# SwiGLU product rows at 1296 or 1284 bytes, one sublayer multiplied backward, and the last input's rows at 1296 bytes

### What is the reference?

```python
def swiglu(x, w_gate, w_up, w_down):
    return (jax.nn.silu(x @ w_gate) * (x @ w_up)) @ w_down      # 1024 -> 2816 -> 1024

for i in range(DEPTH):                                          # DEPTH = 2
    y = swiglu(rms_norm(h, g[0]), ffn_w_gate[i, 0], ffn_w_up[i, 0], ffn_w_down[i, 0])
    h = h + 0.5 * rms_norm(y, g[1])
    u = rms_norm(h, g[2])
    y = mixer_ab(u, ...) if i % 2 == 0 else mixer_cd(u, ...)
    h = h + rms_norm(y, g[3])
    y = swiglu(rms_norm(h, g[4]), ffn_w_gate[i, 1], ffn_w_up[i, 1], ffn_w_down[i, 1])
    h = h + 0.5 * rms_norm(y, g[5])
return h[:, N_META:]
```

### What was edited?

The rows of `hid` get a distance of their own in each SwiGLU sublayer: 324 elements (1296 bytes) for f = 0 and 1, 321 (1284 bytes) for f = 2, 320 as before for f = 3. For f = 1 the down projection takes the columns of its moving operand and of its output in reverse order, last token first; the stored result is the same. The input rows of the last sublayer get 1296 bytes and lose their shift of 192 bytes, so that they begin where those of the others begin; the mixer's output before its out projection (`mixed`) keeps the old place, shift and distance. Tile sizes, waits, and all counts stay as they were.

```diff
+HID_ROW = (324, 324, 321, ROW)
+U_ROW = (ROW, ROW, ROW, ROW, ROW, 324)
+BACKWARD = (False, True, False, False)
...
-        u_room = sb("u_room", [2, KD, ROW], F32R)
-
-        def parts(name, rows_, where, shift):
-
-            both = at(name, [P, 2 * rows_ * ROW], F32R, where)[:, :].rearrange("p (z k c) -> p z k c", z=2, c=ROW)
+        u_room = sb("u_room", [2, KD, max(U_ROW)], F32R)
+
+        def parts(name, rows_, where, shift, row=ROW):
+
+            both = at(name, [P, 2 * rows_ * row], F32R, where)[:, :].rearrange("p (z k c) -> p z k c", z=2, c=row)
             cols = slice(shift // 4, shift // 4 + T)
             return both[:, 0, :, cols], both[:, 1, :, cols]
 
-        inputs = [parts(f"u_{k}", KD, u_place, shift) for k, shift in enumerate(U_AT)]
-        mixed_hi, mixed_lo = inputs[-1]
+        inputs = [parts(f"u_{k}", KD, u_place, shift, row) for k, (shift, row) in enumerate(zip((0, 0, 0, 0, 0, 0), U_ROW))]
+        mixed_hi, mixed_lo = parts("mixed", KD, u_place, U_AT[-1])
...
-        hid_end = hid_place + 2 * KF * ROW * 4
-        hidden = [parts(f"hid_{f}", KF, hid_place, shift) for f, shift in enumerate(HID_AT)]
+        hid_end = hid_place + 2 * KF * max(HID_ROW) * 4
+        hidden = [parts(f"hid_{f}", KF, hid_place, shift, row) for f, (shift, row) in enumerate(zip(HID_AT, HID_ROW))]
...
-            def tile(n, m, bank, rhs_hi, rhs_lo, first=True, last=True, tok=slice(0, T)):
+            def tile(n, m, bank, rhs_hi, rhs_lo, first=True, last=True, tok=slice(0, T), backward=False):
...
                 o = ps[:, bank, tok]
+                if backward:
+                    o, rhs_hi, rhs_lo = o[:, ::-1], rhs_hi[:, :, ::-1], rhs_lo[:, :, ::-1]
...
                             tiles(b + 2 * NPAIR + NT * blk + t, 2 * blk, hid_hi[:, k0:k1, :], hid_lo[:, k0:k1, :],
-                                  first=t == 0, last=t == NT - 1, final=blk == NBLK - 1 and t == NT - 1, tok=tokens(k))
+                                  first=t == 0, last=t == NT - 1, final=blk == NBLK - 1 and t == NT - 1, tok=tokens(k),
+                                  backward=BACKWARD[f])
```

More of the change, by code:

```diff
@@ L1824, in tiles @@
             def tiles(n, bank, rhs_hi, rhs_lo, first=True, last=True, final=False, between=None,
-                      tok=slice(0, T)):
+                      tok=slice(0, T), backward=False):
                 for m in range(2):
-                    ins = tile(n, m, bank + m, rhs_hi, rhs_lo, first, last, tok)
+                    ins = tile(n, m, bank + m, rhs_hi, rhs_lo, first, last, tok, backward)
                     if final and m == 0:
```

### What did one profiled run look like?

One profiled execution on the slowest core, in us unless ns is written; L12 is line 12 of the kernel. 1 busy time (PEld: TensorE's weight loads), 2 busy tenths in 40 slices (PEclk: granted clock), 3 DMA queues, 4 the chain that ended last, 5 costly groups with the idle time before them and its releaser, 6 DMA issues.

```text
span 1081.8 us, 19375 instructions
## 1 busy us (share of the span) xinstructions
PE 1069.1 (99%) x8599; PEld 1040.2 (96%) x8599; DVE 704.9 (65%) x780; ACT 545.2 (50%) x635; POOL 1.6 (0%) x13
## 2 busy tenths in 40 slices
PE   9999999999999999999999999999999999999997
PEld 8999999999999999999999999999999899999986
DVE  6755654488997777665547765564488868766552
ACT  5644443477555765433545634334465766544441
POOL 0000000000000000000000000000000000000000
PEclk9999999999999999999999999999999999999999
DMA  9656556858751445655553655455643344666451
GB/s 316 198 186 189 185 169 165 162 117 193 149 167 45 154 143 172 191 164 176 176 188 119 207 183 182 160 180 181 195 142 117 117 134 161 194 192 212 160 175 40
DMA packets 173072, 180.02 MB, mean 166 GB/s; under 512 B 7508, under 2 KB 165804, under 8 KB 172988
## 3 DMA queue, kind: packets, MB, share of 16 engines
q1 hardware_dynamic: 172668, 177.66, 54.3%
q10 hardware_dynamic: 320, 1.11, 0.3%
HBM read 177.05 MB, written 1.71 MB: 165 GB/s over the span
## 4 chain that ended last, share of the span: by engine, by line
PE 88%; DVE 6%; ACT 2%; DMA 2%; issue 1%; SPq 0%; DVEq 0%; ACTq 0%
PE ps L1819 23%; PE ps L1821 23%; PE ps L1820 23%; PE ps L1925 5%; PE ps L1908 2%; PE ps L1910 2%; PE ps L1909 2%; PE ps L1856 2%; PE ps L1892 1%; PE ps L1853 1%; PE ps L1857 1%; PE ps L2050 1%; DMA a_dram<-dN 1%; DVE w_lo L1195 1%; ACT w_hi L733 1%
## 5 line engine op out<-in xcount | busy, mean ns | idle before, releaser
L1819 PE MATMUL ps<-u,w_hi 128*128 128x272 f32 (+1 forms) x1648 | 472.4, 287 | 1.4 <-DVE w_lo L1195 1.0
L1821 PE MATMUL ps<-u,w_hi 128*128 128x272 f32 (+1 forms) x1648 | 468.5, 284 | 0.0
L1820 PE MATMUL ps<-u,w_lo 128*128 128x272 f32 x1296 | 371.4, 287 | 0.0
L1195 DVE TENSOR_TENSOR w_lo<-raw,w_hi 128x2048 fp32r<-128x2048 f32 (+1 forms) x129 | 285.7, 2237 | 80.2 <-ACT w_hi L733 80.2
L1819 PEld LDWEIGHTS ps<-u,w_hi 128*128 128x128 f32 x1648 | 310.2, 188 | 3.5 <-ACT yT L862 1.2
L1821 PEld LDWEIGHTS ps<-u,w_hi 128*128 128x128 f32 x1648 | 310.2, 188 | 0.0
L733 ACT ACTIVATE w_hi<-raw 128x2048 fp32r<-128x2048 f32 (+1 forms) x129 | 240.2, 1871 | 124.6 <-PE ps L1821 122.9
L1820 PEld LDWEIGHTS ps<-u,w_lo 128*128 128x128 f32 x1296 | 244.1, 188 | 0.3
L1821 PE MATMUL ps<-hid,w_hi 128*128 128x272 f32 x528 | 151.3, 287 | 0.0
L1819 PE MATMUL ps<-hid,w_hi 128*128 128x272 f32 x528 | 151.3, 286 | 0.0
L1820 PE MATMUL ps<-hid,w_lo 128*128 128x272 f32 x528 | 151.3, 286 | 0.0
(11 more groups left out here) (353 smaller groups left out, 1182.4 us busy)
## 6 DMA issues: line engine op xcount, KB each, us to landing
raw<-ffn_w_up SPq DMA_DIRECT2D x33, 1024.0 KB, 5.4
raw<-ffn_w_gate SPq DMA_DIRECT2D x32, 1024.0 KB, 5.4
raw<-ffn_w_down SPq DMA_DIRECT2D x24, 896.0 KB, 5.0
raw<-ab_w_in SPq DMA_DIRECT2D x16, 1024.0 KB, 14.0
raw<-ffn_w_down SPq DMA_DIRECT2D x12, 1024.0 KB, 5.1
raw_far<-ffn_w_gate SPq DMA_DIRECT2D x11, 1024.0 KB, 5.1
raw_far<-ffn_w_up SPq DMA_DIRECT2D x11, 1024.0 KB, 5.3
raw<-cd_w_in SPq DMA_DIRECT2D x9, 1024.0 KB, 5.5
```

Of the source, the lines that this page charges most:

```text
L1195: dve.tensor_tensor(dst, src, w_hi[:, n % NW, 0:rows(n) * CB].bitcast(F32), ALU.subtract)\
L1819: pe.matmul(o, wh, rhs_hi[:, kk, tok], start=first and kk == 0, stop=False)
L1820: pe.matmul(o, wl, rhs_hi[:, kk, tok], start=False, stop=False)
L1821: ins = pe.matmul(o, wh, rhs_lo[:, kk, tok], start=False, stop=last and kk == rows(n) - 1)
```

### How fast was the old version?

| | before |
|---|---|
| median time | 1083.66 us (2 runs, 1083.39 to 1083.93) |
| span of the profiled execution | 1081.8 us |
| mean granted TensorE clock | 0.999 of full speed |
| TensorE matmul busy | 1069.1 us (99%), 8599 matmuls |
| TensorE weight load busy | 1040.2 us (96%) |
| VectorE busy | 704.9 us (65%) |
| ScalarE busy | 545.2 us (50%) |
| DMA | 180.02 MB, 166 GB/s |

### What was expected?

TensorE was taken as the bound; up to 6 us gained in three down projections and up to 4 us lost in the last sublayer were expected to sum near zero: 1083 us, 1075 to 1094 in 8 of 10 cases.

### Faster or slower?

The edit cost 0.84% of the run time.

| | before | after |
|---|---|---|
| median time | 1083.66 us | 1092.64 us (2 runs, 1092.27 to 1093.01) |
| ratio to before | | 1.0084, 95% interval 1.0054 to 1.0113 |
| span of the profiled execution | 1081.8 us | 1090.5 us |
| mean granted TensorE clock | 0.999 | 0.999 |

What follows compares the result with a forecast made beforehand.

Steps and rivals of the forecast that it cites:

- gain of up to 6 us: Three down projections: if the place of a row made 10 cycles (4 ns) a matmul, they would gain up to 6 us.
- The bound: Whole kernel: TensorE is busy for 99% of the span, so only the pace of one matmul can change the time.
- 25 cycles over the columns: Third SwiGLU sublayer's down projection: 297 cycles a matmul of 272 columns, against 15 over 256 columns in the last sublayer.
- The loss in the last sublayer: Last sublayer, put back to no shift: 1056 matmuls would lose 4 ns each, 4 us as a bound.
- those 10 cycles: Surplus over columns, third sublayer's down projection against last sublayer: 10 cycles (4 ns) a matmul, perhaps from row place or column count.
- Rows off a 16-byte multiple: Third sublayer: rows beginning off a 16-byte multiple could cost some cycles a matmul, 1 to 3 us.
- Backward: Backward sublayer's down projection: falling order at half pace would double its 65.3 us, about 1149 us; with milder forms 11%.

### Why was the prediction wrong?

The kernel became 9.0 us slower (1092.64 against 1083.66 us) where 1083 us, gains and losses near zero together, was forecast. 1092.64 lies inside the 1075 to 1094 us given, but the sum was wrong: it set a gain of up to 6 us in three down projections against a loss of up to 4 us in the last sublayer, and all four stretches lost.

- **The main cause.** The pace of a stretch of matmuls depends on where the moving rows begin in SBUF relative to the weights that are loaded beside them, modulo 256 bytes. The kernel before had the best relation of those tried in each of the four stretches: 296.0 cycles from one matmul to the next at 272 columns, 272.1 at 256 columns. The change left it in four stretches and lost 5.4 us in the last sublayer's gate and up projections and 0.9, 1.1 and 1.7 us in the three down projections, of which the mixer behind the first gave 0.4 us back. What shows it: with only the rows of the last sublayer moved by 64 bytes its matmuls took 285.9 cycles. With its weights moved by 64 bytes as well they were back at 272.0, and a down projection whose rows had moved along went from 300.9 back to 296.0, while the stretches whose rows stayed went from 296.0 to 304.0, and the kernel took 1101.02 us.
- **The bound was right.** The prediction held that TensorE is the bound, that no count changes and that only the pace can move the time. TensorE's busy time rose by 9.4 us with 8599 matmuls before and after, and the writes by VectorE and ScalarE kept their 715 and 640 ns.
- **The step that failed.** The prediction set 25 cycles over the columns (272 columns) against 15 (256 columns, input shifted by 192 bytes), allowed that the difference may come from the place of a row, and so gave the down projections up to 6 us to gain and the last sublayer 4 us to lose. But the last sublayer also reads from token 16 on, 64 bytes further, and 64 + 192 + 64 is 64 modulo 256 again: both stretches had their rows at the same place, and the comparison held nothing on the place of a row. With rows at one place and one distance, the surplus is 24 cycles at 272 columns and 16 at 256; why it differs no run shows. In place of a gain of up to 6 us the down projections lost 3.7 us: 296.0 cycles became 300.1 (1296 bytes), 301.0 (1296 bytes, backward) and 303.6 (1284 bytes).
- **The loss in the last sublayer** was named, but as the return of those 10 cycles, 4 us at most. It measured 13 cycles a matmul, 5.4 us. Taking the shift away alone cost 5.5 us in that stretch (114.7 against 109.2 us) and putting the rows 1296 bytes apart alone 4.9 us (114.1 us), so each was enough to leave the good relation, and both together cost no more.
- **Rows off a 16-byte multiple** were allowed 1 to 3 us in the third sublayer with 1284 bytes; that stage lost 1.7 us. The size fits, but the reason is not borne out: with all rows shifted by 16 bytes, a multiple of 16, a down projection took 304.0 cycles, the same as with all shifted by 4. The loss comes without leaving the 16-byte multiple, so the size came out right by luck.
- **Backward** had been given as the way to 1149 us. Alone, with rows as before, it took 300.0 cycles in place of 296.0, 0.9 us for the stage; on top of rows 1296 bytes apart it added 0.2 us. Columns in falling order ran at nearly full pace. As a row read backward also begins at another place (124 and not 64), even the 0.9 us may be the place and not the order.

What is shown is the dependence on the relation, not what happens inside. That TensorE's two reads of SBUF, the weights and the moving rows, get in each other's way fits that only their relation counts. It is argued and not shown: moving the weights also moved where ScalarE, VectorE and the DMA write them, and no run parts the two. The steadiness of the pace settles nothing: the intervals of a stretch spread (standard deviation) by 1.1 ns before and 0.5 ns with all rows at place 80, but by 2.0 ns at place 128.

The Trainium skill, page "TensorE: Matmul & The Clock Gate", section "Step-by-step: what each phase is for", says that the weights and the moving operand have read ports of their own and that loading weights takes no read bandwidth from the running matmul. In this kernel moving the rows alone took the pace from 272.1 to 285.9 cycles, and moving the weights by as much gave it back; if the two reads are the cause, they are not without effect on each other here.

Open: what rows do whose places change from one to the next. They do not take the pace of their own place. 1344 bytes apart gave 301.2 cycles, and the four places taken singly (296.0, 300.9, 304.0, 304.0) average just that, but by chance: sorted by place within that stretch, the intervals were 302.8 cycles at 64, 303.8 at 128, 298.2 at 192 and 299.7 at 0. And 1296 bytes gave 300.1 over sixteen places, within it 300.5 at 64 and 299.2 at 80, where rows that all lie there took 296.0 and 304.0. So the pace hangs on the sequence of rows too, and in such a stretch no single relation can be named.

### What carries over to other kernels?

In a stream of matmuls bound by TensorE, the address of the moving operand modulo 256 bytes, taken against that of the weights, was worth up to 5% of the pace here (272.1 against 285.9 cycles); so count it with every offset in the slice (here the skipped tokens), keep the distance of rows a multiple of 256 bytes so that all rows keep the relation, and try the few relations on the chip. A kept relation can also be a bad one: 304.0 cycles, slower than the 300.1 of rows 1296 bytes apart. A change of memory layout elsewhere can cost as much without touching one instruction: 64 bytes ahead of the weights slowed every 272-column stretch looked at whose rows stayed where they were, from 123.3 to 126.7 ns. And two stretches can be compared for an effect only after working out that they differ in it.

### What did the runs show of the hardware?

- Relation of rows to weights modulo 256 bytes: 296.0 to 304.0 cycles from matmul to matmul at 272 columns, 272.0 to 285.9 at 256 columns, in streams of one weight load for each matmul and with all rows of a stretch at one place. The duration that the profile gives for one matmul moved less (medians of 276 to 282 ns at 256 columns), and that of the weight loads not at all (188 ns): the effect is read from start to start.
- Even the best pace has 16 cycles over its 256 columns and 24 over its 272. The Trainium skill, page "TensorE: Matmul & The Clock Gate", section "Back-to-back issue gap", gives 262 cycles for an isolated gap at 256 columns. The 256-column stretch looked at never had a mean under 272.0 in any run.
- A moving operand and an output taken in falling order ran at 300.0 cycles where rising order took 296.0; the start of the row moved with the order, and the two were not parted.
